# A padding tile ahead of the weight ring is cut from 120 to 24 floats in a two-block transformer kernel

**Trace summary.** The page is one execution under the profiler, slowest core; times in us unless marked ns, Lnnn a source line. Parts: engine busy times, 40 slices in busy tenths (PEclk is TensorE's granted clock), DMA queues, the critical chain, the costliest instruction groups (busy, mean ns, idle before and its releaser), DMA issues.

```text
span 1361.9 us, 20026 instructions
## 1 busy us (share of the span) xinstructions
PE 1282.6 (94%) x8046; PEld 1142.4 (84%) x8046; DVE 981.1 (72%) x1904; ACT 672.6 (49%) x890; POOL 303.4 (22%) x186
## 2 busy tenths in 40 slices
PE   3688988999999999999999999999989997899998
PEld 3566878999999999999888888888867786799997
DVE  6788878889999899844677677767676465655554
ACT  2464354455555555444544554454455554554443
POOL 0025100068876886750000000000000022000000
PEclk8799988999999999999999999999989998999999
DMA  9864647977777767888987878787653441355552
GB/s 365 321 232 153 233 170 264 319 222 238 228 233 232 232 188 247 300 273 302 348 290 267 302 273 307 277 306 275 235 202 131 157 170 63 124 185 188 187 190 86
DMA packets 138287, 317.12 MB, mean 233 GB/s; under 512 B 24783, under 2 KB 71120, under 8 KB 132306
## 3 DMA queue, kind: packets, MB, share of 16 engines
q1 hardware_dynamic: 101106, 265.42, 54.4%
q10 hardware_dynamic: 14016, 33.56, 6.6%
q0 software_dynamic: 23072, 16.86, 6.5%
HBM read 280.61 MB, written 35.20 MB: 232 GB/s over the span
## 4 chain that ended last, share of the span: by engine, by line
PE 79%; DVE 14%; SPq 3%; ACT 2%; DMA 1%; issue 1%; DVEq 0%; ACTq 0%
PE ps L627 11%; PE ps L626 11%; PE ps L625 11%; PE ps L613 10%; PE ps L615 10%; PE ps L614 10%; DVE w_lo L1627 3%; DVE peer_arena L2033 2%; DVE peer_arena L2032 2%; PE ps L591 2%; PE ps L593 2%; PE ps L592 2%; SPq L482 1%; DMA wring<-in_w_in 1%; DVE pages L1707 1%
## 5 line engine op out<-in xcount | busy, mean ns | idle before, releaser
L1627 DVE TENSOR_TENSOR w_lo<-wring,w_hi 128x1024 fp32r<-128x1024 f32 (+1 forms) x404 | 494.8, 1229 | 219.5 <-ACT w_hi L1165 215.5
L1165 ACT CAST w_hi<-wring 128x1024 fp32r<-128x1024 f32 (+1 forms) x404 | 419.5, 1044 | 320.9 <-PE ps L615 207.1
L613 PE MATMUL ps<-hT_hi,w_hi 128*128 128x256 f32 x1344 | 377.8, 281 | 0.9 <-DVE w_lo L1627 0.8
L615 PE MATMUL ps<-hT_hi,w_lo 128*128 128x256 f32 x1344 | 375.9, 280 | 0.0
L614 PE MATMUL ps<-hT_lo,w_hi 128*128 128x256 f32 x1344 | 375.9, 280 | 0.0
L1579 POOL DMA_INDIRECT gates_of_second<-late x128 | 246.6, 1926 | 137.7 <-DMA gates_of_second<-zeros 57.4
L615 PEld LDWEIGHTS ps<-hT_hi,w_lo 128*128 128x128 f32 x1344 | 256.1, 191 | 0.0
L613 PEld LDWEIGHTS ps<-hT_hi,w_hi 128*128 128x128 f32 x1344 | 252.4, 188 | 2.4 <-DVE w_lo L1627 1.3
L614 PEld LDWEIGHTS ps<-hT_lo,w_hi 128*128 128x128 f32 x1344 | 252.6, 188 | 0.2
L627 PE MATMUL ps<-w_hi,a_lo 128*128 128x512 f32 x640 | 251.6, 393 | 0.0
L626 PE MATMUL ps<-w_lo,a_hi 128*128 128x512 f32 x640 | 251.2, 392 | 0.0
(11 more groups left out here) (313 smaller groups left out, 1409.6 us busy)
## 6 DMA issues: line engine op xcount, KB each, us to landing
wring<-in_peer_down SPq DMA_DIRECT2D x32, 2048.0 KB, 8.2
wring<-in_peer_up SPq DMA_DIRECT2D x32, 2048.0 KB, 8.0
wring<-in_w_in SPq DMA_DIRECT2D x12, 2048.0 KB, 10.8
pages<-in_ada_t POOLq DMA_DIRECT2D x32, 512.0 KB, 5.0
acts_by_expert<-pages ACTq DMA_DIRECT2D x32, 512.0 KB, 3.9
peer_arena<-acts_by_expert SPq DMA_DIRECT2D x32, 512.0 KB, 8.8
wring<-in_w_up SPq DMA_DIRECT2D x8, 2048.0 KB, 8.4
wring<-in_w_down SPq DMA_DIRECT2D x8, 2048.0 KB, 7.8
```

The source lines that it names most:

```text
L613: pe.matmul(o, hi[:, k, :], hT_hi[:, k, :], start=(k == 0), stop=False)
L615: mm = pe.matmul(o, lo[:, k, :], hT_hi[:, k, :], start=False, stop=(k == KC - 1))
L1165: act.copy(split_part(kind, w_hi, u, width(kind, j)), part_of(kind, wring[:, n % RING, :], u, width(kind, j))).then_inc(split_hi, 1)
L1627: dve.tensor_tensor(lo, part_of(kind, wring[:, n % RING, :], u, width(kind, j)), hi, ALU.subtract)\
```

**Timings so far.**

- median of 3 executions: 1361.48 us (1359.71 to 1363.83)
- profiled execution: its time, its span: 1363.83 us, 1361.9 us
- granted TensorE clock, mean: 0.977 of full
- TensorE matmuls busy: 1282.6 us (94%)
- VectorE busy: 981.1 us (72%)
- ScalarE busy: 672.6 us (49%)
- GpSimd busy: 303.4 us (22%)
- transfers: 317.12 MB, mean 233 GB/s
- chain that ended last: TensorE 79%, VectorE 14%, SyncE queue 3%

**Computes.**

```python
def peer(h, w_query, sub_keys, expert_down, expert_up):
    ...
    expert_id = jnp.take_along_axis(cand_id.reshape(T, PEER_HEADS, K * K), best_c, axis=-1)
    gate = jax.nn.softmax(best_s, axis=-1)
    ...
        u = expert_down[ib]
        a = jnp.einsum('pd,ped->pe', xb, u).astype(jnp.float32)
        act = jax.nn.gelu(a, approximate=False) * gb
        v = expert_up[ib]
        return jnp.einsum('pe,ped->pd', act.astype(xb.dtype), v)
```

**Patch.** The padding tile that is allocated just ahead of `wring` shrinks from 120 to 24 floats per partition, from 480 to 96 bytes. `wring` then starts at byte 89312 of each partition in place of byte 89696, and every tile that is allocated behind it (`w_hi`, `w_lo`, the small tiles, `a_hi`, `a_lo`, `peer_arena`, `arena`) starts 384 bytes lower as well. The tiles ahead of the padding keep their places. No instruction, transfer, wait or size of another tile is changed.

```diff
         modc = sb("modc", [P, 6 * KC])
         gains = sb("gains", [P, 5, KC])
         small = sb("small", [P, 7, HD])
-        sb("gap_of_weights", [P, 120])
+        sb("gap_of_weights", [P, 24])
         wring = sb("wring", [P, RING, SLOT])
         w_hi = sb("w_hi", [P, PARTS, PART], F32R)
         w_lo = sb("w_lo", [P, PARTS, PART], F32R)
```

**Outcome.** Change in run time: +0.91%.

The changed kernel takes 1373.63 us (median, 1364.04 to 1376.38) where the kernel before took 1360.88 us beside it (1350.69 to 1366.04): ratio 1.0091, 95% interval 1.0072 to 1.0111. The profiled execution took 1368.99 us, its span 1367.0 us. The instructions of every engine are the same and in the same order.

What follows compares the result with a forecast made beforehand. TensorE was taken to bound both expert passes, with transfers pacing only the opening of 34 us. The sum was 1361.5 + 0 = about 1362 us, with 1354 to 1371 us in 8 of 10 cases.

Steps and rivals of the forecast that it cites:

- TensorE bounds the kernel in both expert passes: Both expert passes: TensorE runs without a gap, 200.00 us busy of 200.00; the passes make 362 and 350 us.
- The row named for it: Profile row cited for both expert passes, showing TensorE 200.00 us busy of 200.00.
- the 256-column matmuls start 0.118 us apart: Expert pass with 256-column matmuls: pace read from 18 starts in 402.30 - 400.18 us, giving 362 us.
- the 0.118 us might hold an address cost already: Expert passes: the new phase could equally make matmuls 1% faster, ending at 1355 us.
- no row shows a duration that depends on an address: Whole kernel: no profile duration varies with a tile's place, so the change adds 0 to 1361.5 us.
- only the distances to the tiles ahead of the padding change: SBUF layout: moved tiles keep their mutual distances; distances to x_tok, hT_hi, hT_lo, pages, late change, and phase above 128.
- The term: Whole kernel: the time the change adds through addresses, put at 0 us.
- The strongest way to the other side: Both expert passes: new phase costs the weight operand 1% per matmul, 7 us, 1369 us; slower by over 0.3%: 0.30.
- a slower weight transfer could cost 2 us in the opening: Transfer-paced opening of 34 us: weight transfers 5% slower add at most 2 us, 1364 us; no chance of its own.

**Why the prediction missed: TensorE's pace depends on the distance between its two operands.**

The main cause of the 12.7 us is this. In the changed kernel the distance in SBUF from the activations hT to the split weights, the two operands of one matmul, is 192 bytes above a multiple of 256, where it was 64. At 64, back-to-back 256-column matmuls start either 113.3 or 117.8 ns apart, by stretches; at 192 they start 117.8 ns apart almost throughout. The 512-column matmuls in which the weights of w_in stream against hT go from 229.4 to 233.3 ns. Moving the split copies of the weights alone gave a ratio of 1.013 (there the weights also came to 192 against the activations of the second expert pass), moving hT alone to the same distance 1.0072, moving both together 1.0021 with an interval that holds 1, and moving the ring of raw weights alone 0.9995.

How the loss adds up, from the profiled executions of four kernels at 64 (before, only the ring moved, hT and all behind it moved, padding of 56 floats) and three at 192 (the change, hT moved alone, padding of 88 floats), in us. The stages are bounded by the starts of first matmuls; that of the first expert pass is bounded by the first matmul of L613, and so takes in three of the four slots of w_query:

| stage | at 64, mean (each) | at 192, mean (each) | difference |
|---|---|---|---|
| up to the first matmul of L613 | 223.0 (226.3, 220.0, 220.3, 225.2) | 225.0 (224.9, 224.7, 225.4) | 2.0 |
| most of w_query, and first expert pass | 430.4 (430.6, 430.3, 430.0, 430.8) | 434.3 (434.3, 434.4, 434.2) | 3.9 |
| second expert pass | 354.5 (all) | 354.6 (all) | 0.1 |
| on to the feed-forward layer | 163.4 (163.3, 163.2, 163.6, 163.3) | 165.4 (164.4, 165.2, 166.6) | 2.1 |
| feed-forward layer | 184.9 (187.0, 185.1, 183.8, 183.8) | 188.2 (188.9, 186.9, 188.9) | 3.3 |

The sum is 11.4 us, against 12.7 us between the medians. The first stage is no evidence: at 64 it spreads over 6.3 us, and the kernel with the split copies alone moved, a fourth one at 192 that the table leaves out, took 221.3 us for it (then 434.1, 361.4, 163.2 and 190.6 us).

The pace alone gives most of the sum. The 4032 matmuls of L613 to L615 (w_query, first expert pass, feed-forward layer) average 115.95 ns at 64 and 117.8 ns at 192, 4032 x 1.85 ns = 7.5 us. The 576 matmuls of L591 to L593 with 512 columns go from 229.4 to 233.3 ns, 576 x 3.9 ns = 2.2 us. The 192 of L602 to L604, the same product for one slot of w_query and one of the feed-forward layer, go from 114.8 to 117.8 ns, 0.6 us. That is 10.3 us. The single pair of profiles of the change differs by 5.1 us only. That execution of the kernel before had the longest first stage of the four at 64, and it ran its feed-forward layer at the slow pace, with 1% of its matmuls there at 113.3 ns where the three other kernels at 64 had 72% to 95%.

The rest goes with the clock. In the feed-forward layer of the changed kernel TensorE was busy through 3.4 us at the lower of its two levels (window, PE busy and matmuls started, PEld, DVE, ACT, POOL, granted clock, DMA share, GB/s):

```profile
1182.90:1186.30 3.40, 3.40 (x18) 3.40 (x17) 1.66 (x4) 1.44 (x4) 0.00 (x0) 0.50 0.64 178
```

Its matmuls start 0.21 us apart there in place of 0.118, which costs 1.5 us. The kernel with 88 floats of padding has such a stretch too, and both take 188.9 us for this layer; the one with hT alone moved has none and takes 186.9 us, as long as the kernel before at the same slow pace (187.0 us). Over repeated executions the clock matters more. Those of the changed kernel with a mean granted clock of 0.973 or more took 1367.2 us in the median (7 of 34), those at 0.969 or less 1374.6 us (19 of 34), while the kernel before was at 0.973 or 0.974 in the median. So at a like clock the changed kernel lost 6.3 us, near the 7.4 us between the medians with hT alone moved (median clock 0.973) and below the 10.3 us of the profiles. The other 6.4 us of the 12.7 us went with a lower granted clock. Why the clock was lower more often is not shown; the distance does not settle it alone, as three of ten executions with hT and all behind it moved, at 64, were at 0.966 to 0.968 as well and took 1365 to 1370 us.

Point by point:

- That TensorE bounds the kernel in both expert passes holds. The row named for it is of the second pass alone (200 us busy of 200), but the first has hardly a gap either (199.05 us of 200 from 500 to 700 us). What does not follow is that its time stays as long as no instruction is added. A busy share of 100% is no pace; the same busy 40 us held 355 matmuls or 342.
- That the 256-column matmuls start 0.118 us apart is true of the stretch around 400 us from which it was read, and was carried over the whole pass. In the same trace the matmuls around 600 us start 0.113 us apart. Two paces of one loop at one granted clock were in the trace of the kernel before, and one more stretch would have shown that something apart from the instructions sets the pace. That the 0.118 us might hold an address cost already was said, and it fits.
- That no row shows a duration that depends on an address, so that the change adds 0 us, is the step that failed. The durations of single matmuls (0.28 us) and of the VectorE and ScalarE groups indeed show nothing, before or after. The distance between starts does. That only the distances to the tiles ahead of the padding change had been said, and hT was named among them; what was missing is that hT and the weights are the two operands of one matmul. The term was put at 0; the slower pace measures 6 to 10 us of the 12.7 us.
- The strongest way to the other side was named as 1% more for each matmul of both expert passes, 7 us, 1369 us. The direction and the engine were right; the places were not. The second expert pass loses nothing, because its activations lie behind the weights and move with them; the feed-forward layer, w_in and w_query, which were left out, lose as well. That 7 us is near what the pace cost is luck, as one of its two passes lost nothing. The forecast was 1362 us, with 1354 to 1371 us around it, and the kernel took 1373.63 us.
- That a slower weight transfer could cost 2 us in the opening did not come true. With the ring alone moved the ratio is 0.9995.

The Trainium skill, SBUF — State Buffer, section "Who interferes with whom", gives TensorE two independent read ports, one for the moving operand and one for the weight load, and says that "PE and ACT never wait on anyone". By that the change would cost 0 us. The measurement differs, 1.0072 with hT alone moved against the weights and 1.0021 with both moved together, and it decides. What inside the memory or the array makes the pace depend on it was not looked at, and an interference of the two reads is only the reading that suggests itself.

Two things stay open. The first is which of the two paces a stretch takes at distance 64. In all four profiled kernels of that kind the matmuls ran at 117.8 ns from about 240 us to 477 us or later and mostly at 113.3 ns afterwards; each long stretch without an interruption kept one pace from end to end. In the trace of the kernel before the pace changed right behind a short interruption of the stream, at 484.1 us, where three matmuls of another loop cut in, and it held in the long uninterrupted run from 570.1 to 656.9 us. That an interruption draws the pace anew fits these traces and was not tested. At 192 the fast pace is rare and not absent: with 88 floats of padding 119 matmuls from 483.5 us on, behind the same interruption, started 113.3 ns apart. The second is the clock, as said above. The 1.1 us between the pace's 10.3 us and the sum of the table are about what it costs there: two of the three kernels at 192 lose 1.5 us to it in the feed-forward layer.

**What to carry to other kernels.**

When two tensors feed one stream of matmuls, their distance in SBUF is a parameter of the kernel: here 64 or 192 bytes above a multiple of 256 made a difference of 0.7% to 1.3%, and an allocation between them, even of a tile that nobody reads, can change it. Judge a saturated TensorE by matmuls started per window or by the distance between starts, never by its busy share or by the duration of one matmul, and read it in more than one stretch. When a change only moves tiles, ask for each pair of operands that meet in one instruction whether they move together.

**What the runs showed of the hardware.**

- A back-to-back stream of 128x128 by 256-column float32r matmuls has two stable paces at the same granted clock of 1.00: 113.3 and 117.8 ns. One uninterrupted run of 1727 matmuls kept the slow one, one of 767 the fast one. At 512 columns the averages are 228.9 ns in the second expert pass with the weights 64 above a multiple of 256 from the activations, and 233.3 ns with them at 192. The Trainium skill, TensorE: Matmul & The Clock Gate, section "Back-to-back issue gap", gives 262 and 518 cycles for the isolated gap at 256 and 512 columns, by estimate 109 and 216 ns at 2.4 GHz. All the paces measured here lie above them, by 4% to 8%. For a sustained stream with weight loads the same section gives about 131 ns at 512 columns; the 228.9 ns measured here in such a stream differs, and it decides.
- The loss goes with the remainder: moving the weights by 128 or 384 bytes cost 0.9%, by 256 bytes nothing that shows (1.0013), and moving hT in their place cost 0.7%. It is there with the weights as the loaded operand (256 columns) and as the streaming one (512 columns). Only the remainders 64 and 192 were tried.
- ScalarE's copies and VectorE's subtractions showed no dependence on any of these places: 1229 ns for a subtraction before and after.
